# Key norms of a hybrid decoder: sums of squares as four 64 by 64 tiles of TensorE

## The chip, the cores and the metric

One Trainium2 chip, all 8 NeuronCores, one launch. The metric is the device time in microseconds of the slowest core. Each core owns 128 of the 1024 prompt queries and one of the eight sampled tokens; the keys and values of all tokens are computed on every core.

## The reference

One decoder layer. Of sixteen heads, eight are stick-breaking and eight are forgetting-attention ("FoX"). The keys of the FoX heads are normalised: every key of 64 numbers is divided by its root mean square before a learned gain. The change is in that sum of squares.

```python
def rms_norm(x, g):
    xf = x.astype(jnp.float32)
    y = xf * lax.rsqrt(jnp.mean(xf * xf, axis=-1, keepdims=True) + EPS)
    return (y * g.astype(jnp.float32)).astype(x.dtype)
...
    q_fx = rms_norm(heads(q_fx, H_FOX), q_g)
    k_fx = rms_norm(heads(k_fx, H_FOX), k_g)
```

Then come the two attentions over 1040 keys, a joint output projection and a squared-ReLU MLP.

## The kernel before

The attention goes through 16 steps n = 0 to 15, one head each; two heads make a pair p = n // 2, and the keys of a pair lie in one tile `k` of 128 partitions (a head to 64 of them) by 1042 columns (keys). While TensorE works on step n it also runs **jobs**: matmuls for later steps, listed by hand in `FILL` (run ahead of the step's transposes), `BEFORE_SCORES` and `BEFORE_VALUES`. A job writes one of two PSUM banks in turn (`JOB_BANKS`), and job i may start only when job i - 2, which used the same bank, has been read out ("emptied") by ScalarE or VectorE, whichever `BY_ACT` says. The engines run their own instruction streams in order and meet at semaphores.

Kinds of jobs that matter here: `V` (a block of 128 tokens' values, 24 matmuls in three fp32r passes, emptied by ScalarE, L621), `K` (a third of a pair's keys, emptied by VectorE, L891), `O` (output projection, emptied by VectorE, L934) and **`N`**, the norms. For the pairs 4 to 7 (FoX) ScalarE squares `k` into `norm` (L819). Three `N` jobs, one for each third of the keys (`CHUNKS`: 348, 348 and 346 columns), multiply `norm` by `blockones`, a 128 by 128 matrix with two 64 by 64 blocks of ones, so that each of the 128 rows of the bank holds the sum over its own head (L1269). ScalarE empties each by a logarithm back into `norm` (L628), then takes an exponential of the whole of `norm` (`root_keys`, L651), which gives one over the root; VectorE multiplies the keys by it (L1126, for the last pair L1038).

The N jobs of the pairs 4, 5 and 6 stand in steps 7, 9 and 11 between V jobs: V, N, N, N, V. So the second N waits until ScalarE has emptied the V ahead of the first, the third N waits for the first N to be emptied, and the V behind waits for the second. Those of pair 7 stand in step 12 between transposes (`turn`, L1382) and `scores(13)` (L1358, L1359, L1363), which use other banks; the bank after them is first wanted by jobs of step 13. In step 13 ScalarE and VectorE must prepare the keys of pair 7 (`last_keys`, `keys_high`, `keys_low`) before `scores(14)`, and TensorE runs `O` jobs there.

A 32-bit float matmul appears in the trace as two weight loads and two matmul passes. The last phase, from about 345 us, is the rest of the projection and the MLP, in which TensorE streams 64 weight tiles (L1692, L1700).

Of the kernel before, what the change touches and what calls it, by code (L numbers as in the profile page):

```python
# [24 lines left out]
ACT = mybir.ActivationFunctionType  # L25
# [3 lines left out]
P = 128  # L29
# [5 lines left out]
T = TP + 2  # L35
OWN = SEQ // CORES
NQ = OWN + 1
HD = 64
NH, H_FOX = 16, 8
PAIRS = NH // 2  # L40
SB_PAIRS = PAIRS // 2
# [10 lines left out]
CHUNKS = [(0, 348), (348, 696), (696, T)]  # L52
# [33 lines left out]
    return [("K", p, ci) for ci in range(len(CHUNKS))]  # L86


def norm_jobs(p):
    return [("N", p, ci) for ci in range(len(CHUNKS))]  # L90


def value_jobs(g, a, b):
# [35 lines left out]
def emptied(job):  # L129

    act = job[0] in BY_ACT
    return sum((o[0] in BY_ACT) == act for _, o in JOBS[:JOB[job] + 1])
# [452 lines left out]
def heads_scalar(block, b, s):  # L585
    ps, psf = b["ps"], b["psf"]
    gain, eps, one = b["gains"], b["eps"], b["one"]
# [3 lines left out]
    def _(act):  # L591
# [10 lines left out]
        def empty(job):  # L602

            i = JOB[job]
            bank = ps[:, JOB_BANKS[i % 2], :]
            act.wait_ge(s["job"], i + 1)
            kind = job[0]
            if kind == "own_sum":
                act.activation(b["rown"][:, :], bank[:, 0:NQ], ACT.Ln, scale=1.0 / D, bias=eps[:, :]
                               ).then_inc(s["act_empty"], 1)  # L610
                act.wait_ge(s["act_empty"], emptied(job))
                act.activation(b["rown"][:, :], b["rown"][:, :], ACT.Exp, scale=-0.5).then_inc(s["rown"], 1)
            elif kind == "V":
                _, g, blk = job
                rows = P if blk < NBLK - 1 else T - SEQ
                if blk == 0 and g >= 2:
                    act.wait_ge(s["pv"], 4 * (g - 1))
                    act.wait_ge(s["v_out"][g % 2], 32 * (g // 2))
                if not g:
                    gate_columns(blk, rows, bank)  # L620
                act.activation(b["v"][0:rows, g % 2, blk, :], bank[0:rows, 0:GW], ACT.Copy,  # L621
                               scale=b["rcol"][0:rows, blk:blk + 1]).then_inc(s["act_empty"], 1)
            elif kind == "q_sum":
                act.activation(flat(b["q_sq"][:, :, :]), bank[:, 0:2 * NQ], ACT.Ln, scale=1.0 / HD, bias=eps[:, :]
                               ).then_inc(s["act_empty"], 1)
            elif kind == "N":
                t0, t1 = CHUNKS[job[2]]
                act.activation(b["norm"][:, t0:t1], bank[:, 0:t1 - t0], ACT.Ln, scale=1.0 / HD, bias=eps[:, :]  # L628
                               ).then_inc(s["act_empty"], 1)
            elif kind == "o_sum":  # L630
                act.activation(b["o_root"][:, :], bank[:, 0:NQ], ACT.Ln, scale=2.0 / D, bias=eps[:, :]
                               ).then_inc(s["act_empty"], 1)
                act.wait_ge(s["act_empty"], emptied(job))
                act.activation(b["o_root"][:, :], b["o_root"][:, :], ACT.Exp, scale=-0.5).then_inc(s["o_root"], 1)
            elif kind == "spread":
                if job[1]:
                    act.wait_ge(s["dec_k"], PAGES)
                act.activation(b["q_spread"][:, :], bank, ACT.Copy).then_inc(s["act_empty"], 1)
# [8 lines left out]
            act.activation(b["ks"][at, h, 0:T], b["k"][at, :], ACT.Copy).then_inc(s["ks_hi"], 1)  # L647

        def root_keys(p):
            act.wait_ge(s["act_empty"], emptied(("N", p, len(CHUNKS) - 1)))  # L650
            act.activation(b["norm"][:, 0:T], b["norm"][:, 0:T], ACT.Exp, scale=-0.5).then_inc(s["k_norm"], 1)  # L651

        def weights_of(n):
# [99 lines left out]
        for n in range(LAST):  # L753
            fox, h, p = n >= NH // 2, n % 2, n // 2
            mine = [job for job in FILL[n] if job[0] in BY_ACT]
            first = 0 if fox or not h else 5 if n == 7 else 2
            if not fox:
                act.wait_ge(s["z"], n + 1)

                if n == 0:  # L760
                    act.wait_ge(s["decay_lo"], 1)
                act.activation(thirds(b["a"]), ps[:, 0:3, 0:THIRD], ACT.Exp).then_inc(s["e_done"], 1)
                act.wait_ge(s["capped"], n + 1)
                act.activation(b["a"][:, 0:TZ], b["a"][:, 0:TZ], ACT.Ln, bias=one[:, :]).then_inc(s["l_done"], 1)
                for job in mine[:min(first, 1)]:
                    empty(job)
                for item in SPLIT_AT.get(n, ()) if n in EARLY_SPLITS else ():
                    split_high(item)
                for job in mine[1:first]:
                    empty(job)  # L770
                act.wait_ge(s["x_done"], n + 1)
                act.activation(b["w"][:, n % 2, 0:TP], b["w"][:, n % 2, 0:TP], ACT.Exp).then_inc(s["p_done"], 1)  # L772
            else:
                weights_of(n)
            if n == 8:

                act.wait_ge(s["dve_empty"], emptied(("dec_stick",)))
                act.activation(b["dec_s"][:, 0], b["dec_s"][:, 0], ACT.Exp).then_inc(s["dec_w"], 1)

            if n == 6:  # L780
                act.wait_ge(s["dec_k"], PAGES)
                act.activation(b["dec_sp"][:, :, :], b["dec_s"][:, 0], ACT.Exp).then_inc(s["dec_exp"], 1)
                act.wait_ge(s["dec_cap"], 1)
                act.activation(b["dec_sp"][:, :, :], b["dec_sp"][:, :, :], ACT.Ln, bias=one[:, :]).then_inc(s["dec_log"], 1)

            later, splits = mine[first:], () if n in EARLY_SPLITS else SPLIT_AT.get(n, ())
            new_keys = n % 2 == 1 and p + 1 < PAIRS
            if new_keys and p + 1 >= SB_PAIRS:
                last_norm = ("N", p + 1, len(CHUNKS) - 1)
                before = later.index(last_norm) + 1 if last_norm in later else 0  # L790
                for job in later[:before]:
                    empty(job)
                later = later[before:]
                root_keys(p + 1)
            if new_keys:
                queries_ready(p + 1)
                keys_high(p + 1, 0)
            for job in later[:1]:
                empty(job)
            for item in splits:  # L800
                split_high(item)
            for job in later[1:2]:
                empty(job)
            if new_keys:
                keys_high(p + 1, 1)
            for job in later[2:]:
                empty(job)
            if n in (2, 4):
                g = n // 2 - 1
                act.wait_ge(s["dve_empty"], emptied(("q", 5 + 2 * g)))  # L810
                if g:
                    act.wait_ge(s["q_done"], 1)
                act.activation(b["q_sq"][:, :, :], b["q"][:, SB_PAIRS + 2 * g:SB_PAIRS + 2 * g + 2, :], ACT.Square
                               ).then_inc(s["q_sq"], 1)
            if n % 2 == 0 and SB_PAIRS <= p + 1 < PAIRS:
                act.wait_ge(s["dve_empty"], emptied(("K", p + 1, 2)))
                if p + 1 > SB_PAIRS:
                    act.wait_ge(s["k_done"], p + 1 - SB_PAIRS)
                act.activation(b["norm"][:, 0:T], b["k"][:, :], ACT.Square).then_inc(s["k_sq"], 1)  # L819
            turned_low(n)  # L820
            if n == LAST - 1:
                for job in norm_jobs(7):
                    empty(job)
                root_keys(7)
            turned_tail(n)
            if n in (3, 5):

                act.wait_ge(s["act_empty"], emptied(("q_sum", n // 2 - 1)))
                act.activation(flat(b["q_sq"][:, :, :]), flat(b["q_sq"][:, :, :]), ACT.Exp, scale=-0.5
                               ).then_inc(s["q_norm"], 1)  # L830
            if n < LAST - 1:
                out_moved(n)
            if n == 9:

                act.wait_ge(s["dve_empty"], emptied(("dec_out", 0)))
                act.wait_ge(s["o_moved"], NH // 2)
                act.activation(b["o_sq"][:, :, :], b["o"][:, 0:SB_PAIRS, :], ACT.Square).then_inc(s["o_sq2"], 1)
# [374 lines left out]
def heads_tensor(block, b, s):  # L1212
# [3 lines left out]
    def _(pe):  # L1216
        def run(job):
            i = JOB[job]
# [44 lines left out]
                pe.wait_ge(s["q_sq"], job[1] + 1)  # L1263
                last = pe.matmul(bank[:, 0:2 * NQ], b["blockones"][:, :], flat(b["q_sq"][:, :, :]), start=True, stop=True)
            elif kind == "N":
                _, p, ci = job
                t0, t1 = CHUNKS[ci]
                pe.wait_ge(s["k_sq"], p - SB_PAIRS + 1)
                last = pe.matmul(bank[:, 0:t1 - t0], b["blockones"][:, :], b["norm"][:, t0:t1], start=True, stop=True)  # L1269
            elif kind == "spread":  # L1270

                if job[1]:
# [540 lines left out]
```

## Time and profile before

| what | value |
|---|---|
| median of 3 runs | 463.58 us (462.77 to 467.93) |
| the profiled execution | 464.61 us |
| its span on core 1, the slowest | 462.9 us |
| spans of the other cores | 457.1 to 459.8 us |
| TensorE busy | 443.3 us, 96% |
| ScalarE busy | 222.3 us, 48% |
| VectorE busy | 298.8 us, 65% |
| four stretches of N jobs on core 1 | 207.2, 240.7, 281.1 and 311.0 us |

Times of instructions are microseconds from the start of the span on the slowest core. In the trace PE is TensorE's matmul stream, PEld its weight loads, ACT is ScalarE, DVE is VectorE, POOL is GpSimd. The length of a matmul is modelled by the profiler; what counts for the rate is how far apart matmuls start.

### The profile page before, as it was taken

Reading aid. Unit: us, or ns where it says so; the run is one execution under the profiler, and the core shown is the slowest. Engines: PE = TensorE matmul, PEld = TensorE weight load, DVE = VectorE, ACT = ScalarE, POOL = GpSimd, SP = SyncE. Lnnn points to the kernel's source line nnn. Section 1 sums busy time; section 2 is a strip of 40 time slices with the busy share of each in tenths; the row PEclk is TensorE's granted clock in tenths of the full one; section 3 lists DMA queues with packets and bytes.
Section 4 is the critical chain, followed back from the end, with each engine's and each line's share of the span. In section 5 each row is a group of like instructions: output and inputs, shape, how many; then the busy total and the mean of one; then the engine's idle time right before and its main releaser. Section 6 shows DMA issues by size and latency. Waiting matters only on the chain. (4 is left out here: it accounts for less than half of the span.)

```text
span 462.9 us, 7941 instructions; the slowest of 8 cores (457.1 to 462.9 us)
## 1 busy us (share of the span) xinstructions
PE 443.3 (96%) x3202; PEld 401.3 (87%) x3202; DVE 298.8 (65%) x432; ACT 222.3 (48%) x401; POOL 67.7 (15%) x78
## 2 busy tenths in 40 slices
PE   4999999989999999999999999998998999999997
PEld 4998899889997998987979978896787899999995
DVE  3893377584475747648455177467536988888885
ACT  3945453352165327356336216416317766566661
POOL 1034010000201211003690710320000000000000
PEclk9798999999999999999999999998999999999999
DMA  7955252510313192006031631649666799999801
GB/s 193 319 182 138 92 187 92 183 45 1 113 70 139 38 275 99 1 1 219 14 91 47 175 99 47 205 92 324 223 207 220 238 280 327 334 333 322 312 0 48
DMA packets 21047, 73.22 MB, mean 158 GB/s; under 512 B 3165, under 2 KB 3169, under 8 KB 21010
## 3 DMA queue, kind: packets, MB, share of 16 engines
q1 hardware_dynamic: 16018, 55.71, 37.9%
q0 software_dynamic: 4992, 16.99, 11.4%
q8 instruction: 26, 0.43, 0.4%
q14 instruction: 11, 0.09, 0.1%
HBM read 63.60 MB, written 9.09 MB: 157 GB/s over the span
## 5 line engine op out<-in xcount | busy, mean ns | idle before, releaser
L1207 PE MATMUL ps<-sb_w_hi,sb_h_hi 128*128 128x256 f32 (+3 forms) x288 | 84.6, 294 | 7.7 <-DVE sb_w_lo L870 5.0
L1208 PE MATMUL ps<-sb_w_lo,sb_h_hi 128*128 128x256 f32 (+3 forms) x288 | 83.0, 288 | 0.0
L1209 PE MATMUL ps<-sb_w_hi,sb_h_lo 128*128 128x256 f32 (+3 forms) x288 | 82.8, 287 | 0.0
L1692 PEld LDWEIGHTS ps<-sb_h,sb_late 128*128 128x128 f32 x512 | 61.6, 191 | 3.0 <-issue 0.9
L1207 PEld LDWEIGHTS ps<-sb_w_hi,sb_h_hi 128*128 128x128 f32 (+1 forms) x288 | 53.2, 185 | 11.7 <-issue 6.1
L1692 PE MATMUL ps<-sb_h,sb_late 128*128 128x129 f32 x512 | 62.3, 274 | 0.8 <-ACT sb_h L1595 0.8
L1207 PE MATMUL ps<-sb_h_hi,sb_w_hi 128*128 128x348 f32 (+1 forms) x192 | 62.6, 326 | 0.2 <-DVE sb_k L891 0.2
L1208 PE MATMUL ps<-sb_h_lo,sb_w_hi 128*128 128x348 f32 (+1 forms) x192 | 61.9, 322 | 0.0
L1209 PE MATMUL ps<-sb_h_hi,sb_w_lo 128*128 128x348 f32 (+1 forms) x192 | 61.8, 322 | 0.0
L1208 PEld LDWEIGHTS ps<-sb_w_lo,sb_h_hi 128*128 128x128 f32 (+1 forms) x288 | 53.4, 185 | 0.6
L1209 PEld LDWEIGHTS ps<-sb_w_hi,sb_h_lo 128*128 128x128 f32 (+1 forms) x288 | 53.3, 185 | 0.6
L1585 ACT ACTIVATE sb_d_hi<-sb_late 128x1024 fp32r<-128x1024 f32 x32 | 33.8, 1056 | 12.8 <-PE ps L1700 12.8
L1659 DVE SCALAR_TENSOR_TENSOR sb_new_sum<-sb_late,sb_u,sb_new_sum 128x1024 f32<-128x1024 f32 x31 | 39.6, 1277 | 0.0
L1630 DVE TENSOR_TENSOR sb_d_lo<-sb_late,sb_d_hi 128x1024 fp32r<-128x1024 f32 x32 | 39.0, 1221 | 0.9
L1207 PEld LDWEIGHTS ps<-sb_h_hi,sb_w_hi 128*128 128x128 f32 x192 | 36.1, 188 | 1.6 <-issue 1.0
L1209 PEld LDWEIGHTS ps<-sb_h_hi,sb_w_lo 128*128 128x128 f32 x192 | 36.2, 188 | 0.1
L1208 PEld LDWEIGHTS ps<-sb_h_lo,sb_w_hi 128*128 128x128 f32 x192 | 36.2, 188 | 0.0
L1403 PE MATMUL ps<-sb_turned,sb_v 128*64 128x128 f32 (+8 forms) x288 | 27.3, 243 | 2.1 <-DVE sb_turned L1066 2.0
L1403 PEld LDWEIGHTS ps<-sb_turned,sb_v 128*64 128x64 f32 (+1 forms) x288 | 23.0, 136 | 6.5 <-issue 5.8
L891 DVE TENSOR_TENSOR sb_k<-ps,sb_rstd 128x348 f32<-128x348 f32 (+1 forms) x24 | 12.3, 512 | 23.2 <-PE ps L1209 15.1
L1358 PE MATMUL ps<-sb_ks,sb_qs 128*128 128x348 f32 x96 | 25.6, 368 | 0.0
L772 ACT ACTIVATE sb_w<-sb_w 128x1040 f32<-128x1040 f32 x8 | 8.6, 1073 | 29.1 <-DVE sb_w L1091 29.1
(262 smaller groups left out, 790.1 us busy)
## 6 DMA issues: line engine op xcount, KB each, us to landing
sb_late<-w_late SPq DMA_DIRECT2D x64, 512.0 KB, 7.0
sb_raw<-w_first SPq DMA_DIRECT2D x22, 512.0 KB, 7.2
k_out<-sb_k POOLq DMA_DIRECT2D x8, 520.5 KB
v_out<-sb_v POOLq DMA_DIRECT2D x4, 1024.0 KB, 4.7
sb_raw<-w_late SPq DMA_DIRECT2D x8, 512.0 KB, 4.4
sb_raw<-x_all SPq DMA_DIRECT2D x4, 521.0 KB, 9.7
sb_v<-x_all SPq DMA_DIRECT2D x4, 521.0 KB, 13.4
sb_cache<-w_v SPq DMA_DIRECT2D x2, 528.0 KB, 9.3
```

Source lines behind the costliest of these rows:

```text
L772: act.activation(b["w"][:, n % 2, 0:TP], b["w"][:, n % 2, 0:TP], ACT.Exp).then_inc(s["p_done"], 1)
L891: dve.tensor_tensor(b["k"][:, t0:t1], bank[:, 0:t1 - t0], b["rstd"][:, t0:t1], ALU.mult).then_inc(done, 1)
L1207: pe.matmul(out, hi[0], hi[1], start=start, stop=False, skip_group_check=True)
L1208: pe.matmul(out, hi[0], lo[1], start=False, stop=False, skip_group_check=True)
L1209: return pe.matmul(out, lo[0], hi[1], start=False, stop=stop, skip_group_check=True)
L1358: pe.matmul(z, b["qs"][:, n % 2, part, :], b["ks"][:, n % 2, t0:t1], start=(part == 0), stop=False)
L1403: last = pe.matmul(ps[h * HD:(h + 1) * HD, OUT_BANK, q0:OWN], b["v"][0:keys, g % 2, blk, col:col + HD], b["turned"][0:keys, blk, q0:OWN], ...
L1585: act.activation(d_hi[:, j % RING, :], tile("down", j), ACT.Copy).then_inc(d_high, 1)
L1630: dve.tensor_tensor(d_lo[:, j % RING, :], tile("down", j), f(d_hi[:, j % RING, :]), ALU.subtract).then_inc(low, 1)
L1659: dve.scalar_tensor_tensor(new_sum[:, :], tile("down", j), new, new_sum[:, :], ALU.mult, ALU.add).then_inc(low, 1)
L1692: last = pe.matmul(up_bank(j), tile("up", j)[:, k * P:(k + 1) * P], h2[:, k, :], start=(k == 0), stop=(k == KT - 1))
```

## The change

The N jobs of a pair are cut otherwise. Before: three jobs by columns, each over both heads, 128 by 128 weights. Now: job 0 is head 0, job 1 is head 1, and job 2 (`NORM_REST`) is the last 18 columns of both. A head's job has two matmuls with 64 by 64 ones as weights: its own 64 rows by keys 0 to 511 into partitions 0 to 63 of the bank, and by keys 512 to 1023 into partitions 64 to 127. So jobs 0 and 1 together use the four 64 by 64 tiles of the array. ScalarE empties a head's job by two logarithms of 64 partitions by 512 columns, and signals after the second. The number, place and banks of the jobs, and what waits for them, are the same.

```diff
+NORM_REST = 2
...
 def norm_jobs(p):
-    return [("N", p, ci) for ci in range(len(CHUNKS))]
+
+    return [("N", p, part) for part in (0, 1, NORM_REST)]
+
+
+def norm_pieces(job):
+
+    head, half = job[2], T // 2 - T // 2 % P
+    if head == NORM_REST:
+        return [(slice(0, P), slice(0, P), 2 * half, T)]
+    rows = slice(head * HD, (head + 1) * HD)
+    return [(rows, slice(i * HD, (i + 1) * HD), i * half, (i + 1) * half) for i in range(2)]
...
             elif kind == "N":
-                t0, t1 = CHUNKS[job[2]]
-                act.activation(b["norm"][:, t0:t1], bank[:, 0:t1 - t0], ACT.Ln, scale=1.0 / HD, bias=eps[:, :]
-                               ).then_inc(s["act_empty"], 1)
+                pieces = norm_pieces(job)
+                for rows, out, t0, t1 in pieces:
+                    done = act.activation(b["norm"][rows, t0:t1], bank[out, 0:t1 - t0], ACT.Ln, scale=1.0 / HD, bias=eps[out, :])
+                done.then_inc(s["act_empty"], 1)
...
             elif kind == "N":
-                _, p, ci = job
-                t0, t1 = CHUNKS[ci]
-                pe.wait_ge(s["k_sq"], p - SB_PAIRS + 1)
-                last = pe.matmul(bank[:, 0:t1 - t0], b["blockones"][:, :], b["norm"][:, t0:t1], start=True, stop=True)
+                pe.wait_ge(s["k_sq"], job[1] - SB_PAIRS + 1)
+                for rows, out, t0, t1 in norm_pieces(job):
+                    last = pe.matmul(bank[out, 0:t1 - t0], b["blockones"][rows, rows], b["norm"][rows, t0:t1], start=True, stop=True)
```

On TensorE in step 7 the jobs stand, before, between the last matmuls of a V job (L1207 to L1209) and the first of the next:

```order
L1209 MATMUL ps<-sb_w_hi,sb_h_lo 128x256
L1269 MATMUL ps<-sb_norm,sb_blockones 128x348 x2
L1269 MATMUL ps<-sb_norm,sb_blockones 128x346
L1207 MATMUL ps<-sb_w_hi,sb_h_hi 128x256
L1208 MATMUL ps<-sb_w_lo,sb_h_hi 128x256
```

and after, with its line numbers 13 or 14 higher:

```order
L1223 MATMUL ps<-sb_w_hi,sb_h_lo 128x256
L1282 MATMUL ps<-sb_norm,sb_blockones 64x512 x4
L1282 MATMUL ps<-sb_norm,sb_blockones 128x18
L1221 MATMUL ps<-sb_w_hi,sb_h_hi 128x256
L1222 MATMUL ps<-sb_w_lo,sb_h_hi 128x256
```

Nothing moved there against its neighbours; three matmuls have become five.

On ScalarE in step 7, before, from a split of weights (L596) through the V job ahead of the norms (L621) to the exponentials behind them (L772 of the step's weights, L651 of `root_keys`):

```order
L596 ACTIVATE sb_w_hi<-sb_raw 128x1024
L621 ACTIVATE sb_v<-ps,sb_rcol 128x256
L628 ACTIVATE sb_norm<-ps,sb_eps 128x348 x2
L628 ACTIVATE sb_norm<-ps,sb_eps 128x346
L772 ACTIVATE sb_w<-sb_w 128x1040
L651 ACTIVATE sb_norm<-sb_norm 128x1042
```

and after:

```order
L609 ACTIVATE sb_w_hi<-sb_raw 128x1024
L634 ACTIVATE sb_v<-ps,sb_rcol 128x256
L642 ACTIVATE sb_norm<-ps,sb_eps 64x512 x4
L642 ACTIVATE sb_norm<-ps,sb_eps 128x18
L786 ACTIVATE sb_w<-sb_w 128x1040
L665 ACTIVATE sb_norm<-sb_norm 128x1042
```

Again no neighbour moved; three logarithms have become five, four of them of 512 columns.

## Rows read from the trace of the kernel before

**Rows 1.** The page: busy time, share of the span, instructions; then PE clock in 40 slices.

```profile
PE 443.3 (96%) x3202; PEld 401.3 (87%) x3202; DVE 298.8 (65%) x432; ACT 222.3 (48%) x401; POOL 67.7 (15%) x78
...
PEclk9798999999999999999999999998999999999999
```

**Rows 2.** Waits of TensorE's loads, 207 to 285 us: total us, times, longest.

```profile
PEld ps L1207 <- ACT sb_norm L628: 1.6, 3, 0.5
PEld ps L1269 <- ACT sb_v L621: 1.6, 3, 0.5
```

**Rows 3.** TensorE in order of time, step 7: start us, us, instruction.

```profile
207.20 2.24 PE L1269 MATMUL ps<-sb_norm,sb_blockones 128*128 128x348 f32 x6
209.42 0.39 PE L1207 MATMUL ps<-sb_w_hi,sb_h_hi 128*128 128x256 f32 x1
```

**Rows 4.** ScalarE in order of time, step 7; in brackets idle time before.

```profile
207.40 0.47 ACT L621 ACTIVATE sb_v<-ps,sb_rcol 128x256 f32<-128x256 f32 x1 [1.41 <-PE ps L1209]
207.99 0.55 ACT L628 ACTIVATE sb_norm<-ps,sb_eps 128x348 f32<-128x348 f32 x1
208.82 1.21 ACT L628 ACTIVATE sb_norm<-ps,sb_eps 128x348 f32<-128x348 f32 x2 [0.28 <-PE ps L1269]
209.93 1.06 ACT L772 ACTIVATE sb_w<-sb_w 128x1040 f32<-128x1040 f32 x1
...
215.32 0.46 ACT L621 ACTIVATE sb_v<-ps,sb_rcol 18x256 f32<-18x256 f32 x1 [0.48 <-PE ps L1209]
```

**Rows 5.** ScalarE's groups by shape, whole span: count, busy us, mean ns, idle.

```profile
L647 ACT ACTIVATE sb_ks<-sb_k 64x1042 fp32r<-64x1042 f32 x16 | 17.2, 1074 | 5.5 <-DVE sb_k L1126 2.6 <-DVE sb_k L891 2.4 <-DVE sb_k L1038 0.2
...
L628 ACT ACTIVATE sb_norm<-ps,sb_eps 128x348 f32<-128x348 f32 x8 | 4.4, 550 | 1.9 <-PE ps L1269 1.6
...
L819 ACT ACTIVATE sb_norm<-sb_k 128x1042 f32<-128x1042 f32 x4 | 4.3, 1068 | 20.0 <-DVE sb_k L891 20.0
...
L732 ACT ACTIVATE sb_rstd<-ps,sb_eps 128x1042 f32<-128x1042 f32 x1 | 1.1, 1132 | 1.0 <-PE ps L1420 1.0
...
L716 ACT ACTIVATE sb_rcol<-ps,sb_eps 128x9 f32<-128x9 f32 x1 | 0.3, 270 | 9.1 <-PE ps L1411 9.1
```

**Rows 6.** TensorE in order of time, step 14, with tiles of 32 columns (128*32).

```profile
332.93 0.27 PE L1382 MATMUL ps<-sb_ident,sb_w 128*16 128x128 f32 x1
333.13 1.48 PE L1334 MATMUL ps<-sb_cache,sb_dec_t 128*32 128x512 f32 x10
...
334.44 0.60 PE L1334 MATMUL ps<-sb_cache,sb_dec_t 128*32 128x512 f32 x2
334.46 0.60 PE L1334 MATMUL ps<-sb_a,sb_dec_t 128*32 128x512 f32 x2
```

**Rows 7.** Busy time of the engines in stretches: the N jobs of step 9; clock third from last.

```profile
240.70:242.93 2.23, 2.23 (x9) 0.80 (x7) 0.00 (x0) 1.57 (x3) 2.15 (x3) 1.00 0.00 0
```

**Rows 8.** TensorE in order of time, steps 12 and 13.

```profile
311.01 2.24 PE L1269 MATMUL ps<-sb_norm,sb_blockones 128*128 128x348 f32 x6
...
316.84 1.16 PE L1260 MATMUL ps<-sb_q,sb_raw 128*128 128x129 f32 x8
...
319.86 1.16 PE L1260 MATMUL ps<-sb_q,sb_raw 128*128 128x129 f32 x8 [1.75 <-DVE sb_x_own L934]
```

**Rows 9.** ScalarE, then VectorE, in order of time, steps 12 and 13.

```profile
313.29 0.55 ACT L628 ACTIVATE sb_norm<-ps,sb_eps 128x346 f32<-128x346 f32 x1 [0.35 <-PE ps L1269]
313.87 1.07 ACT L651 ACTIVATE sb_norm<-sb_norm 128x1042 f32<-128x1042 f32 x1
...
314.98 1.30 DVE L1038 SCALAR_TENSOR_TENSOR sb_k<-sb_k,sb_qk_gain,sb_norm 128x1042 f32<-128x1042 f32 x1 [3.00 <-ACT sb_norm L651]
```

**Rows 10.** Stretches of core 1, then of cores 0 and 4; clock is third from last.

```profile
321.60:325.20 3.60, 3.60 (x16) 2.86 (x15) 2.11 (x4) 0.29 (x1) 0.00 (x0) 0.53 0.82 336
...
312.30:319.20 6.90, 5.16 (x30) 4.24 (x29) 5.93 (x14) 4.03 (x8) 0.37 (x1) 0.75 0.83 270
...
312.30:319.20 6.90, 5.15 (x39) 4.17 (x37) 6.51 (x15) 4.38 (x8) 0.60 (x1) 1.00 0.86 305
```

More of the change, by code:

```diff
@@ L649, in root_keys @@
         def root_keys(p):
-            act.wait_ge(s["act_empty"], emptied(("N", p, len(CHUNKS) - 1)))
+            act.wait_ge(s["act_empty"], emptied(("N", p, NORM_REST)))
             act.activation(b["norm"][:, 0:T], b["norm"][:, 0:T], ACT.Exp, scale=-0.5).then_inc(s["k_norm"], 1)
@@ L788, in _ @@
             if new_keys and p + 1 >= SB_PAIRS:
-                last_norm = ("N", p + 1, len(CHUNKS) - 1)
+                last_norm = ("N", p + 1, NORM_REST)
                 before = later.index(last_norm) + 1 if last_norm in later else 0
```

## The prediction

> **What bounds the kernel now.** The page comes first: TensorE is busy 96% of the span, ScalarE 48% [rows 1], so a microsecond in which TensorE stands still is lost unless a later wait takes it back. Next are the waits of TensorE around the norms: at each of the three places between V jobs its loads wait some 0.5 us for the V ahead to be emptied and some 0.5 us more, before the V behind, for the second norm to be emptied [rows 2]. So the two banks already pace these places, not the array alone. In step 7 the first norm pass starts at 207.20 and the next V at 209.42, 2.22 us later [rows 3]; step 9 has the same 2.23 us [rows 7], and step 11 repeats it. Call the first norm pass zero. ScalarE then empties the old V from 0.20 to 0.67, the first norm from 0.79, the second from 1.62 to 2.17, and goes on to L772 at 2.73 [rows 4]. Thus TensorE goes on 0.05 us after ScalarE has finished the second norm. What sets the end of the place is the chain first norm's matmuls, emptying of norm 0, emptying of norm 1, V.
>
> In step 12 the same jobs stand ahead of scores that use other banks. There the end is the chain through L651 (313.87), the scaled keys on VectorE (L1038 at 314.98, after 3.00 us of waiting for L651) and, seven instructions later, the emptying of an O job, for which TensorE waits 1.75 us until 319.86 [rows 8, 9].
>
> **The change part by part: the matmuls.** Before, six passes a pair; now eight of 512 columns and two of 18. No 64 by 64 tile stands in this trace, but tiles of 32 columns do: sixteen passes of 512 columns start from 333.13 to 334.46 [rows 6]. If they went one by one with the (334.44 - 333.13) / 3 = 0.44 us that lies between the waves of four, the last would start 15 x 0.44 = 6.6 us after the first, not 1.33. So tiles of one shape overlap, four at a time, and each wave costs one pass, 0.44 us, with 0.60 from a pass's start to its end. The last transpose ahead of them starts at 332.93 and they 0.20 later, although eight 129-column passes of L1260 in one shape take 1.16 us [rows 8], so about (1.16 - 0.27) / 7 = 0.13 from one to the next; I allow 0.1 us for the change of tile shape. A head's job has two column tiles of two passes each, so two waves: norm 0's matmuls end at 0.1 + 0.44 + 0.60 = 1.14. The bounds: in one wave of all (0.70), or one by one, 0.1 + 3 x 0.44 + 0.60 = 2.02. I take the two waves, nearest to [rows 6]. Norm 1 may start when the old V is empty, at 0.73, and is done before ScalarE comes to it, whether or not tiles of other rows overlap too.
>
> **The emptying.** Here the change costs. A logarithm from PSUM takes 0.550 us for 348 columns and 1.132 for 1042 [rows 5], 0.84 ns a column, so 0.55 + 164 x 0.84 ns = 0.69 for 512. That it has 64 partitions saves nothing: L647 with 64 takes 1.074 for 1042 columns, L819 with 128 takes 1.068 [rows 5]. Behind each other with no wait such instructions overlap by 0.10 (L772 starts at 209.93, the logarithms before it end at 208.82 + 1.21 = 210.03 [rows 4]), so one adds 0.59. With 0.05 for each signal: norm 0 is emptied from 1.19 and 1.78 to 2.47, norm 1 from 2.37 and 2.96 to 3.65. The V behind starts at 3.70 instead of 2.22: **1.48 us later**. Before, 694 columns stood in this chain in two instructions, partly under the matmuls; now 2048 in four. The 18 columns wait for norm 0 (2.52), and their logarithm, some 0.28 us by L716 with 9 columns [rows 5], begins at 3.55 and ends at 3.83. L772 starts at 3.73 instead of 2.73, 1.0 us later.
>
> Who pays? TensorE is 1.48 us late with everything behind, at three places: 4.44 us. ScalarE is late by only 1.0, and already waited 0.48 us for TensorE at the last V of step 7 [rows 4], so it stays the one that waits, and VectorE's turn at the copies that TensorE waits for next comes through that V. Nothing there gives time back. The V jobs' own work, the transposes and the MLP (TensorE at 9 tenths or more in nearly every slice [rows 1]) only start later.
>
> In step 12 the chain through ScalarE counts. L651 before started at 2.86 after the first pass, 0.03 after the last logarithm (313.29 + 0.55 to 313.87 [rows 9]); now at 3.83 + 0.03 = 3.86. VectorE's keys, the O job's emptying and TensorE at 319.86 follow **1.0 us later**. The scores between are some 0.6 late, and hide ahead of that wait.
>
> The sum is 3 x 1.48 + 1.0 = 5.4 us. Against the profiled execution of 464.61 that is 470.0; this execution was 1.03 above the median, and on the median of 463.58 it is **469.0 us**, 1.2% slower. Less than 1% either way is about what a measurement of this kernel can tell from no change; 1% is 468.2.
>
> **Rivals.**
> - *The array pays and the bank does not* (not slower). If ScalarE kept pace, eight passes in four tiles would take 2 x 0.44 = 0.88 us a pair instead of six times (348 / 512) x 0.44 = 1.8: 0.9 x 4 less, 460.0. The Trainium skill ("TensorEngine Tiling (Array Packing)", Theoretical Speedup) gives up to 2x for each dimension of 64, and by that rule alone the change gains. It decides only if norm 1 is empty by 2.17 as now; from 1.19 that leaves 0.98 us for four instructions, a quarter microsecond each, which needs the price to go by elements and more. With half the price for half the partitions (0.26 + 0.43 / 2 = 0.47 us, 0.37 apart) V starts at 1.19 + 3 x 0.37 + 0.47 + 0.05 = 2.82 and step 12 loses about 0.1: 1.9 us, 465.5. L647 beside L819 speaks against both [rows 5]. Together 0.07.
> - *Later waits take a part back.* If what TensorE waits for next follows ScalarE's 1.0 us and not TensorE's 1.48, the sum is 3 x 1.0 + 1.0 = 4.0: 467.6. The 0.48 us for which ScalarE waits on TensorE in step 7 speaks against it [rows 4]. 0.13.
> - *The tiles overlap less.* If the second tile's first pass runs only beside the first tile's second, norm 0 ends 0.44 later, and so does all behind: 4 x 0.44 more, 470.8. The Trainium skill ("TensorE: Matmul & The Clock Gate", Part 3: Packing small matmuls) says that matmuls start and end strictly in program order; by that rule it would be so if the two passes of a product follow each other in the program. The waves of four in [rows 6] speak against it, but not whether the passes there stand in another order. One by one, norm 0 ends at 2.02, norm 1 at 3.78, V starts 2.9 late and step 12 loses 2.4: 474.8. Together 0.11.
> - *The clock.* TensorE now pauses from about 1.6 to 3.7 at each place, but for the 18 columns. The pauses around 318 us in step 13, 1.75 us the longest, are on all cores [rows 8]; in the stretch around it the clock is 0.75 of full on core 0 and 1.00 on core 4, and core 1 stood at 0.53 over 3.6 us soon after [rows 10], so nearly all of that stretch at 1.2 GHz. I count three such falls on eight cores, of which these rows show two. A fall costs 3.6 x 0.47 = 1.7 us of matmuls. One more on the slowest core gives 470.7, two 472.4. The page's clock digits fall nowhere else between 50 and 310 us [rows 1]. 0.17.
>
> **How the numbers follow.** The forecast, 5.4 us with 0.6 either way for the prices on ScalarE and the change of tile shape, has 0.52: 469.0. The range from 466.5 to 472.5 takes in the part given back, the tiles half overlapped and a fall or two of the clock; left out are the array's gain, tiles one by one and more falls, some 0.15. Slower by over 1%: three quarters of the forecast's 0.52 (it lies only 0.8 us beyond the bound), the clock and the tiles, less something for the measurement: 0.64. Within 1%: 0.33. Faster by over 1%: 0.03, since only a gain on the array with less bad luck of the clock gives it.
>
> **What the profile after would show.** The new L1282 passes start in pairs 0.44 us apart; L642 has sixteen of 64x512 at 0.69 us and four of 128x18 near 0.28. The V behind the norms in steps 7, 9 and 11 starts 3.7 us after the first norm pass, and its load waits for L642 about 1.1 us where it waited 0.5. L665 in step 12 starts 3.9 us after the first pass. If L642 takes 0.5 us or less, the price per column was wrong; if the V starts at 3.7 and the time is yet within 0.5% of before, a later wait gave it back, or the pace was not TensorE's; if V starts at 4.1 or 5.1, the tiles did not overlap; if the clock's digits show new falls behind the norms, the clock took a share.

## The result, and the profile after

| | before | after |
|---|---|---|
| median, first comparison | 463.17 us (461.69 to 467.93, 4 runs) | 475.34 us (474.22 to 480.56, 4 runs) |
| median, second comparison (E5 below) | 463.94 us (17 runs) | 474.53 us (474.31 to 477.87, 4 runs) |
| profiled execution | 464.61 us, slowest span 462.9 | 475.17 us, slowest span 473.4 |
| spans of the eight cores | 457.1 to 462.9 us | 467.5 to 473.4 us |

The changed kernel is slower: ratio 1.0267, 95% interval 1.0161 to 1.0372, and 1.0287 [1.0236, 1.0337] in the second comparison. The forecast of 469.0 us had the sign and about half of the size; 475.3 lies outside its range of 466.5 to 472.5. (Of E2 below the time is not used, because in most of its executions one die ran at a lower clock than the other.)

The page after, with TensorE's busy time and its clock in 40 slices, as in [rows 1]:

```profile
PE 446.4 (94%) x3218; PEld 404.0 (85%) x3218; DVE 298.8 (63%) x432; ACT 228.0 (48%) x409; POOL 68.5 (14%) x78
...
PEclk9798999999999999999999998998899999999999
```

TensorE's share fell from 96% to 94%, and the clock shows 8 in three slices (284 to 296 and 320 to 343 us) where it had one. The waits of TensorE's loads between 206 and 290 us (total us, times, longest), beside [rows 2]:

```profile
PEld ps L1282 <- ACT sb_norm L642: 5.2, 3, 1.7
PEld ps L1221 <- ACT sb_norm L642: 3.3, 3, 1.1
```

Before, the loads of each place waited three times: for the V ahead and for norm 1, some 0.5 us each [rows 2], and for norm 0:

```profile
PEld ps L1269 <- ACT sb_norm L628: 1.1, 3, 0.4
```

Now the waits for norm 0 and norm 1 are 1.7 and 1.1 us; the one for the V ahead is still 0.4. TensorE in order of time in step 7, beside [rows 3]:

```profile
206.81 1.71 PE L1282 MATMUL ps<-sb_norm,sb_blockones 64*64 64x512 f32 x8
209.37 0.40 PE L1282 MATMUL ps<-sb_norm,sb_blockones 128*128 128x18 f32 x2 [0.85 <-ACT sb_norm L642]
210.77 0.39 PE L1221 MATMUL ps<-sb_w_hi,sb_h_hi 128*128 128x256 f32 x1 [1.01 <-ACT sb_norm L642]
```

The next V starts 3.96 us after the first norm pass, where it was 2.22, and TensorE stands still twice, for 0.85 and for 1.01 us. All eight cores have 3.95 or 3.96 in steps 7, 9 and 11. ScalarE over the same stretch, beside [rows 4]:

```profile
206.92 0.47 ACT L634 ACTIVATE sb_v<-ps,sb_rcol 128x256 f32<-128x256 f32 x1 [1.41 <-PE ps L1223]
207.94 3.09 ACT L642 ACTIVATE sb_norm<-ps,sb_eps 64x512 f32<-64x512 f32 x5 [0.54 <-PE ps L1282]
210.92 1.07 ACT L786 ACTIVATE sb_w<-sb_w 128x1040 f32<-128x1040 f32 x1
```

The five logarithms (the view puts the one of 18 columns with the four) run without a wait for 3.09 us. Their groups by shape, beside [rows 5]:

```profile
L642 ACT ACTIVATE sb_norm<-ps,sb_eps 64x512 f32<-64x512 f32 x16 | 10.9, 683 | 3.0 <-PE ps L1282 2.8
...
L642 ACT ACTIVATE sb_norm<-ps,sb_eps 128x18 f32<-128x18 f32 x4 | 1.1, 278 | 0.1
```

Each of the four takes 0.683 us; they start 0.69, 0.71 and 0.69 us apart, so one begins only when the one ahead of it has ended. Steps 12 and 13, first TensorE, beside [rows 8]:

```profile
319.14 1.09 PE L1282 MATMUL ps<-sb_norm,sb_blockones 64*64 64x512 f32 x8
321.70 0.40 PE L1282 MATMUL ps<-sb_norm,sb_blockones 128*128 128x18 f32 x2 [1.47 <-ACT sb_norm L642]
...
325.79 1.16 PE L1274 MATMUL ps<-sb_q,sb_raw 128*128 128x129 f32 x8
329.37 1.01 PE L1274 MATMUL ps<-sb_q,sb_raw 128*128 128x129 f32 x3 [2.32 <-DVE sb_x_own L948]
```

then ScalarE and VectorE, beside [rows 9]:

```profile
320.27 3.09 ACT L642 ACTIVATE sb_norm<-ps,sb_eps 64x512 f32<-64x512 f32 x5 [1.16 <-PE ps L1282]
323.39 1.08 ACT L665 ACTIVATE sb_norm<-sb_norm 128x1042 f32<-128x1042 f32 x1
...
324.50 1.30 DVE L1052 SCALAR_TENSOR_TENSOR sb_k<-sb_k,sb_qk_gain,sb_norm 128x1042 f32<-128x1042 f32 x1 [4.49 <-ACT sb_norm L665]
```

The root L665 starts 4.25 us after the first pass, where it was 2.86. The O job behind it starts 10.23 us after the first pass, where it was 8.85, with a wait of 2.32 us instead of 1.75. Last, stretches of core 1: the place of step 7, then behind the places of steps 9 and 11, and step 13. The clock is third from last, as in [rows 7, 10]:

```profile
206.81:210.77 3.96, 2.11 (x11) 0.69 (x10) 3.68 (x11) 3.23 (x6) 1.89 (x2) 1.00 0.14 48
246.40:250.00 3.60, 3.60 (x20) 3.60 (x19) 2.01 (x5) 2.63 (x4) 0.00 (x0) 0.53 0.02 5
290.80:294.30 3.50, 3.50 (x19) 3.50 (x18) 2.52 (x5) 2.02 (x4) 0.58 (x1) 0.51 0.08 33
328.30:335.30 7.00, 5.93 (x25) 5.09 (x26) 4.63 (x10) 2.58 (x7) 0.00 (x0) 0.51 0.53 217
```

TensorE is busy all through the second and third stretch, and at 1.2 GHz for nearly all of them. Before, core 1 stood at half nowhere between 45 and 450 us but in step 13 [rows 10].

**Where the time came from.** I set the start of each matmul of core 1 against the same matmul before. The distance grows by 1.83 us over each place in steps 7, 9 and 11 (1.74 in which V is later after the first pass, and 0.09 because that pass starts 0.21 us after the matmul ahead of it instead of 0.12). It grows by some 1.5 more while the clock is at half behind steps 9 and 11, and the rest comes in steps 12 and 13. From 345 us to the end it is level, so on this core no later wait gives any of it back.

### The profile page after: what moved, and what is told of

Read it like the earlier page. It is cut to its first block and busy times, and to the rows that moved or that the text cites. A ratio compares the mean times of both kernels' runs of the same rounds, so it can differ in the third digit from the quotient of the medians.

```text
span 473.4 us, 7981 instructions; the slowest of 8 cores (467.5 to 473.4 us)
## 1 busy us (share of the span) xinstructions
PE 446.4 (94%) x3218; PEld 404.0 (85%) x3218; DVE 298.8 (63%) x432; ACT 228.0 (48%) x409; POOL 68.5 (14%) x78
## 5 line engine op out<-in xcount | busy, mean ns | idle before, releaser
L1221 PE MATMUL ps<-sb_w_hi,sb_h_hi 128*128 128x256 f32 (+3 forms) x288 | 85.9, 298 | 10.7 <-DVE sb_w_lo L884 5.2
L1222 PE MATMUL ps<-sb_w_lo,sb_h_hi 128*128 128x256 f32 (+3 forms) x288 | 84.3, 293 | 0.0
L1223 PE MATMUL ps<-sb_w_hi,sb_h_lo 128*128 128x256 f32 (+3 forms) x288 | 84.2, 292 | 0.0
L1221 PEld LDWEIGHTS ps<-sb_w_hi,sb_h_hi 128*128 128x128 f32 (+1 forms) x288 | 54.7, 190 | 13.2 <-issue 6.2
L1222 PEld LDWEIGHTS ps<-sb_w_lo,sb_h_hi 128*128 128x128 f32 (+1 forms) x288 | 54.8, 190 | 0.6
L1223 PEld LDWEIGHTS ps<-sb_w_hi,sb_h_lo 128*128 128x128 f32 (+1 forms) x288 | 54.7, 190 | 0.6
L1598 ACT ACTIVATE sb_d_hi<-sb_late 128x1024 fp32r<-128x1024 f32 x32 | 33.8, 1057 | 12.7 <-PE ps L1713 12.7
L634 ACT ACTIVATE sb_v<-ps,sb_rcol 128x256 f32<-128x256 f32 (+1 forms) x30 | 14.1, 470 | 19.8 <-PE ps L1223 19.5
```

What stands on the lines that cost most here:

```text
L1221: pe.matmul(out, hi[0], hi[1], start=start, stop=False, skip_group_check=True)
L1222: pe.matmul(out, hi[0], lo[1], start=False, stop=False, skip_group_check=True)
L1223: return pe.matmul(out, lo[0], hi[1], start=False, stop=stop, skip_group_check=True)
L1598: act.activation(d_hi[:, j % RING, :], tile("down", j), ACT.Copy).then_inc(d_high, 1)
```

## The experiments

One theory was left, with three rivals. **A:** the emptying sets the places, and the pauses it leaves on TensorE make the clock fall, some 1.5 us each. Its rivals: **B**, the clock answers to the 64 by 64 tiles themselves; **C**, the falls cost nothing, a later wait covers them; and **D**, 64 partitions are emptied at half price and the tiles are what is slow. E1 to E4 shared a chip on which the kernel before took 472.48 us (467.77 to 483.06, 13 runs). In the traces of these four, pairs of cores have long stretches at 0.81 of the clock, most of them behind 375 us; so there the places are read, not small differences of time. E5 to E8 shared a second chip and E9 had a third; their traces have no such stretch.

### E1: the pauses at the norms filled

```diff
...
+            for _ in range(times):
+                pe.matmul(ps[:, place, 0:P], b["ones"][:, :], b["ones"][:, :], start=True, stop=True)
...
```

Four of these (two passes each) stand behind the second and the third N job of steps 7, 9 and 11, and six behind the second of step 12, in a bank that is free there.

> The changed kernel, with idle matmuls of ones (128 by 128, 4 a pause, 6 in step 12) into a bank that nobody uses then, where TensorE waits for the logarithms: after the second head's job and after the 18 columns. The emptying is untouched. Theory A (the pauses make the clock fall, and each fall costs about 1.5 us): the V behind the norms still starts 3.96 us after the first norm pass, but the granted clock stays at full behind steps 7, 9 and 11; the slowest core gets back two or three falls, so about 471 to 472 us against 475.3. Rival B (the 64 by 64 tiles themselves let the clock fall): the same falls and 475. Rival C (the falls cost nothing on the path): the falls go and the time stays at 475.

Measured: 478.74 us (477.17 to 480.06), ratio 1.0141 [1.0068, 1.0214]. TensorE of core 5 in step 7:

```profile
209.14 1.71 PE L1294 MATMUL ps<-sb_norm,sb_blockones 64*64 64x512 f32 x8
210.78 1.16 PE L1241 MATMUL ps<-sb_ones 128*128 128x128 f32 x8
211.78 0.32 PE L1294 MATMUL ps<-sb_norm,sb_blockones 128*128 128x18 f32 x2
211.94 1.14 PE L1241 MATMUL ps<-sb_ones 128*128 128x128 f32 x8
213.09 0.39 PE L1221 MATMUL ps<-sb_w_hi,sb_h_hi 128*128 128x256 f32 x1
```

and stretches of the same core:

```profile
200.00:300.00 100.00, 97.59 (x741) 86.25 (x740) 53.62 (x85) 48.84 (x88) 34.75 (x32) 1.00 0.29 85
329.10:332.50 3.40, 3.40 (x18) 2.81 (x17) 2.63 (x7) 1.09 (x2) 0.00 (x0) 0.50 0.47 192
434.20:449.30 15.10, 15.10 (x92) 14.04 (x91) 11.36 (x13) 8.14 (x17) 0.00 (x0) 0.81 1.00 307
```

V still starts 3.95 us after the first pass, so the fill costs the places nothing, and no core has a stretch of half clock between 200 and 300 us. The tiles are all there: B falls. In step 13, whose wait of 2.3 us was not filled, all eight cores fell, as the second row shows. The third is this chip's own stretch at 0.81. Because of such stretches the total could not decide between A and C.

### E2: the kernel before, with each of the first two logarithms taken three times

```diff
...
+                if job[2] < 2:
+                    for again in range(2):
...
+                        log().then_inc(s["again"], 1)
+                        act.wait_ge(s["again"], count)
+                log().then_inc(s["act_empty"], 1)
```

> The kernel before with its 128 by 128 matmuls and thirds; the first two thirds of each pair are emptied three times over, each waiting for the one ahead, so that TensorE pauses about as long as in the changed kernel, without any small tile. Theory A: the V behind starts about 4.1 us after the first norm pass (2.22 before), 1.9 later at three places, step 12 is about 1.7 later, and the clock falls behind the places as in the changed kernel: 7.4 plus 3 to 4.5 us, about 474 us. Rival B (tiles make the clock fall): no more falls than before, about 470.6 us.

Measured: 487.51 us (480.52 to 501.37), of which no use is made, as said above. TensorE of core 7 in step 7:

```profile
210.91 1.58 PE L1274 MATMUL ps<-sb_norm,sb_blockones 128*128 128x348 f32 x4
213.47 0.85 PE L1274 MATMUL ps<-sb_norm,sb_blockones 128*128 128x346 f32 x2 [0.98 <-ACT sb_norm L628]
215.07 0.46 PE L1212 MATMUL ps<-sb_w_hi,sb_h_hi 128*128 128x256 f32 x1 [0.76 <-ACT sb_norm L628]
```

V starts 4.16 us after the first pass, with no tile of 64 by 64, and the clock fell to half behind 12 of the 24 places. A stretch behind step 9 on core 6:

```profile
250.50:253.90 3.40, 3.40 (x19) 3.40 (x18) 1.94 (x4) 2.53 (x4) 0.00 (x0) 0.51 0.02 5
```

So pauses of this kind, without any small tile, are followed by the same falls.

### E3: one logarithm for a head's job instead of two

```diff
-                for rows, out, t0, t1 in pieces:
-                    done = act.activation(b["norm"][rows, t0:t1], bank[out, 0:t1 - t0], ACT.Ln, ...)
...
+                    done = act.activation(b["mask_sb"][:, at:at + 512], bank[:, :], ACT.Ln, ...)
...
```

The eight tile matmuls stay; the logarithm of 128 partitions by 512 columns goes to a buffer of masks, so the norms are left out.

> The changed kernel with its tiles; each head's job is emptied by one logarithm of 128 by 512 into a tile that nobody reads any more, instead of two of 64 by 512 into the norms. So the norms of the FoX keys are left out (the squares go into the exponential). Theory A (the emptying is the whole delay): the V behind starts about 2.5 us after the first norm pass, 0.3 later than before at each place; no falls of the clock beyond those before; about 464 us. Rival B (tiles make the clock fall): the V at 2.5 us, the falls as in the changed kernel, about 468 us. If the V still starts near 4 us, the tiles and not the logarithms held it.

Measured: 473.52 us, ratio 1.0048 [1.0000, 1.0097]. On core 2, TensorE and then ScalarE in step 7:

```profile
205.79 1.71 PE L1285 MATMUL ps<-sb_norm,sb_blockones 64*64 64x512 f32 x8
207.65 0.40 PE L1285 MATMUL ps<-sb_norm,sb_blockones 128*128 128x18 f32 x2 [0.15 <-ACT sb_mask_sb L645]
208.28 0.38 PE L1224 MATMUL ps<-sb_w_hi,sb_h_hi 128*128 128x256 f32 x1 [0.24 <-ACT sb_mask_sb L645]
...
206.91 1.32 ACT L645 ACTIVATE sb_mask_sb<-ps,sb_eps 128x512 bf16<-128x512 f32 x2 [0.54 <-PE ps L1285]
```

V starts 2.49 us after the first pass. Two instructions of twice the partitions take 1.32 us where four take 2.8: the price goes by instructions and columns. With pauses of 0.15 and 0.24 us no fall follows any of the 24 places. So of the 1.74 us by which V comes later in the changed kernel, 1.47 go with the split logarithms. The other 0.27 stay with the same tiles: the first logarithm starts 1.12 us after the first pass instead of 0.79 and each takes 0.14 longer, while the 0.28 us for which the second waited [rows 4] are gone.

### E4: a head's two logarithms read the partitions that they write

```diff
                 for rows, out, t0, t1 in pieces:
+                    if job[2] != NORM_REST:
+                        out = rows
```

Both logarithms of a job now begin at one partition, 0 for head 0 and 64 for head 1.

> The changed kernel, in which both logarithms of a head's job read and write the same partitions (0 to 63 for head 0, 64 to 127 for head 1), so that the start partition changes twice in the five instructions instead of four times. The sums of keys 512 to 1023 of head 0 and of keys 0 to 511 of head 1 are thus taken from the wrong half of the bank. Theory: ScalarE overlaps two instructions by 0.1 us only if both have the same start partitions; so the second starts 0.59 us after the first instead of 0.70, and the V behind starts about 3.75 us after the first norm pass instead of 3.96; 0.2 us a place, some 0.8 us in all. Rival (the spacing of 0.70 comes from the 512 columns or from reading one bank twice): 3.96 as in the changed kernel.

Measured: 479.54 us in two runs, ratio 1.0169 [1.0006, 1.0332]. ScalarE and TensorE of core 7 in step 7:

```profile
205.95 2.84 ACT L644 ACTIVATE sb_norm<-ps,sb_eps 64x512 f32<-64x512 f32 x5 [0.54 <-PE ps L1284]
...
204.83 1.71 PE L1284 MATMUL ps<-sb_norm,sb_blockones 64*64 64x512 f32 x8
207.26 0.40 PE L1284 MATMUL ps<-sb_norm,sb_blockones 128*128 128x18 f32 x2 [0.72 <-ACT sb_norm L644]
208.54 0.39 PE L1223 MATMUL ps<-sb_w_hi,sb_h_hi 128*128 128x256 f32 x1 [0.89 <-ACT sb_norm L644]
```

The row of five is 2.84 us long instead of 3.09, and V starts at 3.71 instead of 3.96. The four logarithms of 512 columns start 0.585, 0.695 and 0.59 us apart: the two of a job overlap by 0.10, and where the partition changes from 0 to 64 there is none. This is the overlap that the prediction had assumed for all.

### E5 and E6: the changed kernel again, and the same with all its pauses filled

E5 is the changed kernel itself. E6 is E1 with nine more such matmuls ahead of the O job that waits in step 13:

```diff
             for job in FILL[n]:
+                if job == out_jobs(2)[0]:
+                    for _ in range(9):
+                        pe.matmul(ps[:, TURN_BANKS[1], 0:P], b["ones"][:, :], b["ones"][:, :], start=True, stop=True)
                 run(job)
```

> The changed kernel once more, beside the next three. All theories: the value job behind the norms starts 3.96 us after the first norm pass in steps 7, 9 and 11, the logarithms of a head's job start 0.70 us apart. Theory A (the pauses make the clock fall, and each fall costs some 1.5 us): two or three stretches of granted clock near 0.5 per core between 200 and 300 us, and the time 4 to 6 us above that of the next kernel. Rival C (the falls cost nothing, because a later wait takes them back): the same falls, and the time within 1 us of the next kernel's.

> The changed kernel with extra matmuls of ones in TensorE's pauses, those of the four places and, as new here, nine (two passes each, 0.11 us a pass by the first filled run, so 2.0 us) in the wait of 2.3 us ahead of an O job in step 13. They write a bank that is free. Theory A: no stretch of half clock between 45 us and the end on any core, the value jobs still start 3.96 us after the first norm pass, and the time is 4 to 6 us below the changed kernel beside it (three falls of 1.5 us, and one of 1.7 in step 13). Rival C: the falls are gone and the time stays within 1 us of the changed kernel's. Rival B (it is the 64 by 64 tiles, not the pause, that the clock answers to): the falls stay.

Measured on one chip, where before took 463.94 us: E5 474.53, ratio 1.0287 [1.0236, 1.0337]; E6 471.18 (469.10 to 473.06), ratio 1.0176 [1.0139, 1.0214]. Core 5 of E5 in three stretches that follow the places of steps 9 and 11 and the wait of step 13:

```profile
244.40:247.70 3.30, 3.30 (x18) 3.30 (x17) 2.13 (x5) 2.22 (x4) 0.00 (x0) 0.50 0.02 5
285.30:288.60 3.30, 2.89 (x13) 2.89 (x14) 1.46 (x3) 2.38 (x6) 0.00 (x0) 0.50 0.00 0
326.30:329.60 3.30, 3.30 (x16) 2.69 (x15) 2.56 (x5) 0.38 (x1) 0.00 (x0) 0.50 0.17 68
```

and core 5 of E6 over the same stretches:

```profile
244.40:247.70 3.30, 3.28 (x28) 3.09 (x28) 0.97 (x1) 2.73 (x6) 0.00 (x0) 1.00 0.00 0
285.30:288.60 3.30, 3.28 (x28) 3.09 (x27) 1.37 (x2) 2.38 (x6) 0.00 (x0) 1.00 0.00 0
326.30:329.60 3.30, 3.30 (x25) 2.88 (x24) 3.02 (x6) 0.42 (x2) 0.00 (x0) 1.00 0.02 6
```

In the first stretch 18 passes run at half clock and 28 at full (the first of these are the fill's): ten passes, 0.12 us apart at full clock, are 1.2 us lost. No fall follows a place or the wait of step 13 on any core of E6. Two others were left in mid-run, where none was expected: at 142 us on core 4, and at 272 us on core 1 behind the stop shown below. The slowest core gains 3.35 us over E5, less than the 4 to 6 expected; the median core of a run gains 5.65 (470.6 to 464.95 us, medians over the four runs). C falls. The slowest core kept less, as in each run of E6 it stood 2.6 to 6.2 us above the median core (2.0 to 4.1 in E5). In the profiled run that began near 267 us on cores 0 and 1, far from the norms, with waits of TensorE that nothing in the trace releases (this row is of core 1):

```profile
269.08 0.32 PE L1223 MATMUL ps<-sb_h_hi,sb_w_lo 128*128 128x348 f32 x1 [1.31 <-issue]
```

Two cores of E8 stand still at the same place; the cause was not tried.

### E7: the kernel before, with each third's logarithm cut in two of 64 partitions

```diff
-                act.activation(b["norm"][:, t0:t1], bank[:, 0:t1 - t0], ACT.Ln, ...)
+                for h in range(2):
+                    rows = slice(h * HD, (h + 1) * HD)
+                    done = act.activation(b["norm"][rows, t0:t1], bank[rows, 0:t1 - t0], ACT.Ln, ...)
...
```

> The kernel before, with each third's logarithm taken as two of 64 partitions by 348 columns (TensorE's norms as before, 128 by 128). Theory A with a price by instructions and columns (0.55 us for 348 columns whatever the partitions, no overlap when the start partition changes, so 0.575 apart): the value job starts 0.79 + 4 x 0.575 + 0.05 = 3.1 us after the first norm pass instead of 2.22, at three places, and the root in step 12 starts 1.4 us later: 4.1 us slower than before, and the falls of the clock as in the changed kernel if pauses of 1 us are enough, else none. Rival D (64 partitions cost half, and the changed kernel is slow because of its tiles on TensorE): the value job starts 2.2 to 2.5 us after the first pass and the time is that of before within 1 us.

Measured: 468.21 us beside 463.94, ratio 1.0155 [1.0100, 1.0210]. On core 3, ScalarE and TensorE in step 7:

```profile
205.49 3.36 ACT L630 ACTIVATE sb_norm<-ps,sb_eps 64x348 f32<-64x348 f32 x6
...
204.70 1.58 PE L1271 MATMUL ps<-sb_norm,sb_blockones 128*128 128x348 f32 x4
206.64 0.85 PE L1271 MATMUL ps<-sb_norm,sb_blockones 128*128 128x346 f32 x2 [0.36 <-ACT sb_norm L630]
207.77 0.39 PE L1209 MATMUL ps<-sb_w_hi,sb_h_hi 128*128 128x256 f32 x1 [0.28 <-ACT sb_norm L630]
```

Six logarithms in 3.36 us are 0.56 apart, with no overlap; V starts 3.07 us after the first pass, by 3.1 expected, and the time is 4.3 us above before, by 4.1 expected. That the totals agree is partly luck: all eight cores fell to half clock behind the wait of 2.52 us in step 13, which the sum of 4.1 did not hold. D falls: cutting the emptying by partitions is slow with no tile at all. Pauses of 0.36 and 0.28 us were followed by no fall.

### E8 and E9: two versions of the kernel before, without tiles

E8 sets the norms of steps 9 and 11 apart, with a V job behind each, and fills the wait of step 13 with seven matmuls; E9 only fills that wait.

```diff
-    9: value_jobs(3, 0, 1) + norm_jobs(5) + value_jobs(3, 1, 5) + [("dec_out", 0)],
+    9: norm_jobs(5)[:1] + value_jobs(3, 0, 1) + norm_jobs(5)[1:2] + value_jobs(3, 1, 2) + norm_jobs(5)[2:] + value_jobs(3, 2, 5) + [("dec_out", 0)],
...
```

> A candidate from the kernel before, without tiles: in steps 9 and 11 the three norm jobs stand between value jobs, one after each (N, V, N, V, N, V), so that TensorE does not wait for the bank's emptying, and in step 13 seven matmuls of ones fill the wait of 1.75 us. Theory A: 0.4 to 0.5 us less of waiting at each of the two places, and no fall of the clock at 315 to 325 us, 1.7 us on the cores that have one: 1 to 2.6 us faster than before (0.2 to 0.6%). Rival C: at most 1 us faster, the falls gone all the same. If VectorE's keys come later because the third norm does, the scores of the next step wait and it is as slow as before or slower.

> The kernel before, with nothing changed but seven matmuls of ones (two passes each, 1.55 us) in TensorE's wait of 1.75 us in step 13. Theory A (the pause makes the clock fall, and a fall of 3.4 us at half costs 1.7 us at most): no stretch of half clock at 315 to 325 us on any core, and, since before has one on three or four of eight cores and the slowest is often another, 0 to 1 us faster than before. Rival C (falls are taken back by a later wait): falls gone, time the same within 0.3 us. If the extra matmuls delay the O job behind them, 0.1 to 0.3 us slower.

Measured: E8 464.16 us, ratio 1.0031 [0.9997, 1.0066]; E9 463.46, ratio 0.9980 [0.9941, 1.0019] to the kernel before on its own chip. Neither can be told from before. In E9 the wait ahead of the O job on core 4 shrank to 0.18 us, and no core fell in step 13:

```profile
315.98 1.16 PE L1260 MATMUL ps<-sb_q,sb_raw 128*128 128x129 f32 x8 [0.18 <-DVE sb_x_own L934]
```

Three cores of the profiled run before fell there, each once. Matmul by matmul, these three gain 1.5 us in step 13 and keep it to the end, and the other five gain nothing there: no later wait takes it back, but the medians do not show it. In E8 steps 9 and 11 each became only some 0.1 us shorter (0.4 to 0.5 expected), and the third logarithm, and with it the root, came later (L651 of step 11 on core 0 at 281.75 us instead of 279.44). On core 0 TensorE then waited ahead of the values of step 11, which started at once before:

```profile
291.26 1.68 PE L1403 MATMUL ps<-sb_turned,sb_v 128*64 128x128 f32 x18 [1.28 <-DVE sb_turned L1066]
```

On every core the matmuls lost 1.3 us against before at this wait.

## Why the prediction was wrong

**What bounds the place: right.** The V behind the norms still starts 0.05 us after the second norm is emptied, and E3 and E7 move its start by the logarithms alone.

**The matmuls: right.** Passes of one wave start together, and the second passes 0.48 us later (0.44 foretold); norm 0 ends 1.08 us after the first pass (1.14 foretold, with 0.1 in it for the tile shape, by which the first pass itself came later). In step 12, where no bank is waited for, the tiles of both heads start within 0.02 us of each other, and all eight passes take 1.09 us. The rival by which tiles overlap less falls here: second passes of the first tile do not hold back first passes of the next. The prediction had set beside it that matmuls start and end in program order, from the Trainium skill ("TensorE: Matmul & The Clock Gate", Part 3: Packing small matmuls); whether that holds here stays open, since no trace shows in which order the passes stand in the program.

**The logarithm's price: right; its overlap: wrong.** 0.683 us measured, 0.69 foretold; 0.278 and 0.28 for 18 columns. But 0.10 us of overlap was taken off each, from two instructions of 128 partitions [rows 4]. The Trainium skill says likewise that instructions of ScalarE back to back overlap by 93 ns ("ScalarE: Activation LUTs", What ACT_TABLE_LOAD costs). The runs agree only where both begin at the same partition: 0.10 in E4 within a job (0.05 and 0.10 in E3), none in E4 between jobs, between the logarithms of E7, or between those of the changed kernel. So V came 3.96 us after the first pass instead of 3.70. The 1.48 of the forecast held the 0.1 for the tile shape; measured with it, a place cost 1.83, and the difference is the three lost overlaps, of 0.10 to 0.12 each, with 0.04 from the matmuls. In step 12 four lost overlaps put the root 1.39 us later after the first pass, and the O job 1.38; with the tile shape that is 1.48 instead of 1.0.

Without the clock the sum by these sizes is 3 x 1.83 + 1.48 = 7.0 us, where 5.4 was forecast. E6 confirms it matmul by matmul: on cores 3 to 7, which did not fall in step 13 before, the distance to before grows by 1.8 us over each place and by 1.5 in steps 12 and 13. By the times E6 lies 7.2 us above before, and 5.9 on the median core (464.95 against 459.03).

**The clock: the step that failed most.** It was a rival at 0.17, with a fall or two in mind, and the forecast put it at nothing. The falls that followed, counted over the profiled runs:

| kernel | TensorE's pauses at a place, us | places followed by half clock | wait in step 13, us | cores that fell there |
|---|---|---|---|---|
| before | under 0.1 | 0 of 24 | 1.75 | 3 of 8 |
| changed, with E5 | 0.85 + 1.01 | 30 of 48 | 2.32 | 14 of 16 |
| E2 | 0.98 + 0.76 | 12 of 24 | 2.31 | 6 of 8 |
| E4 | 0.72 + 0.89 | 14 of 24 | 2.20 | 4 of 8 |
| E3 | 0.15 + 0.24 | 0 of 24 | 1.38 | 1 of 8 |
| E7 | 0.36 + 0.28 | 0 of 24 | 2.52 | 8 of 8 |
| E1 | filled | 0 of 24 | 2.31 | 8 of 8 |
| E6 | filled | 0 of 24 | 0.32 | 0 of 8 |

The prediction gave the step-13 pause of 1.75 us and a fall behind it on three of eight cores, and its own new pauses were two of together over 1.8 us at three places. At the same rate that was one fall more on every core, at 1.2 to 1.7 us, and no reason stands for leaving it out of the forecast but that the page's clock falls nowhere else between 50 and 310 us. Nor does that rate follow from the length of a pause. Before, TensorE paused in that stretch too, on every core; on core 1 its longest two were these:

```profile
98.03 0.39 PE L1207 MATMUL ps<-sb_w_hi,sb_h_hi 128*128 128x256 f32 x1 [1.67 <-ACT sb_v L621]
219.82 1.68 PE L1403 MATMUL ps<-sb_turned,sb_v 128*64 128x128 f32 x18 [1.14 <-DVE sb_turned L1066]
```

The eleven profiled runs have 88 traces of a core. The first of these pauses was followed by a fall in none of the 88, the second in none of 80 (E7, in which it is 0.67 us, left out), and one of 0.91 us ahead of 143.52 us in 6 of 88. What sets the pairs of pauses at the norms apart from these single ones was not tried and stays open. What the runs show is that filling the pairs removed the falls (E1, E6), and that a pair without any tile brings them (E2). Measured, the clock cost 3.4 us on the slowest core and 5.7 on the median one (E6 against E5). With 7.0 that makes 10.4 to 12.7; the two comparisons show 12.2 and 10.6, and 11.6 on the median core in the second.

**The other rivals.** That later waits take a part back was wrong: on core 1 nothing came back. That the array pays and the bank does not was wrong as well: the tiles do shorten TensorE's part (in step 12 eight passes in two waves 0.48 us apart, where six started some 0.29 us apart), but the end of the place is ScalarE's.

## What to carry to other kernels

Before work is cut finer on a fast engine, count the instructions and columns that the emptying engine must then take in the chain; 64 partitions cost it what 128 do. Take an overlap of instructions only from a row whose neighbours begin at the same partition. Treat a new pause of TensorE as two prices, the pause and the clock behind it. The second can't be read off the length of one pause already in the trace (here 1.75 us was followed by a fall on three of eight cores, and 1.67 us on none), so give it room in the forecast, and measure it with a run in which the pause is filled.

## What was not expected of the hardware

- ScalarE's overlap of some 0.10 us between neighbours is lost when the partition at which they begin changes, in the input alone or in input and output: 12 to 26 ns lie between them instead (changed kernel, E4, E7). A change in the output alone was not tried.
- A pair of pauses of 0.7 to 1.0 us, ahead of and behind the last norm job, was followed by half clock at half to two thirds of the places; pairs up to 0.36 us by none in 48, and a single pause of 1.65 to 1.69 us by none in 88.
- Four 64 by 64 tiles take their passes of 512 columns in two waves 0.48 us apart, also across both halves of the rows (changed kernel, step 12).
